# Three gated attention branches of a hybrid step: the factor gate over denominator moves from the outputs into the turning of the probabilities

## What was changed

Gate over denominator no longer multiplies the outputs. For branches two and three VectorE makes, for each head, a diagonal matrix of it, and TensorE turns a probability block by a product with that diagonal where it was a transpose against the identity. For the compressed branch VectorE multiplies the probabilities themselves. All three branches add up in one output bank per tile, and one VectorE operation multiplies it by silu(z). The turning of the coefficients, its copies, the three scalings and GpSimd's additions are gone.

```diff
...
-        scaled, coefT = sb("o_scaled", [P, 2, 3, 512]), sb("coef_T", [P, 2, 512])
+        weight = sb("softmax_weights", [P, 2, G, P])
         mx, neg = sb("row_max_cmp", [P, 2, H]), sb("neg_max_att", [P, 4, G])
-        den, coef = sb("den_att", [P, 2, 3, H]), sb("coef_att", [P, 2, 3, H])
+        den, coef = sb("den_att", [P, 2, 2, H]), sb("coef_cmp", [P, H])
...
                 def turn(n, some):
                     kind, i, br, hh = units[n]
-                    pe.wait_ge(p_ready, heads_done[n])
+                    if kind == "cmp":
+                        pe.wait_ge(cmp_weighted, i + 1)
+                    else:
+                        pe.wait_ge(weights_ready, heads_done[n] - i - 1)
                     for g, s, blocks in some:
                         if g >= 2:
                             wait_copied(pe, g - 2)
                         for x, (b, half) in enumerate(blocks):
-                            src = p[:, n % 2, 0, half * P:(half + 1) * P] if kind == "cmp" else p[:, n % 2, half, b * P:(b + 1) * P]
-                            last = nc.tensor.transpose(e.ps[:, 4 + g % 2, x * P:(x + 1) * P], src, e.ident)
+                            out = e.ps[:, 4 + g % 2, x * P:(x + 1) * P]
+                            if kind == "cmp":
+                                last = nc.tensor.transpose(out, p[:, n % 2, 0, half * P:(half + 1) * P], e.ident)
+                            else:
+                                last = mm(nc, out, p[:, n % 2, half, b * P:(b + 1) * P], weight[:, n % 2, half, :], True, True)
                         last.then_inc(t_done, 1)
-
-                def turn_coef(i, kind):
-
-                    g = closing[i, kind]
-                    pe.wait_ge(coef_ready, 3 * i + kind + 1)
-                    wait_copied(pe, g - 2)
-                    for hh in range(HG):
-                        for half in range(G):
-                            h = half * HG + hh
-                            c = coef[:, i % 2, kind, h:h + 1].broadcast_to([P, HD])
-                            last = mm(nc, e.ps[half * HD:(half + 1) * HD, 4 + g % 2, hh * P:(hh + 1) * P], c, e.ident, True, True)
-                    last.then_inc(t_done, 1)
 
                 def values(n):
                     kind, i, br, hh = units[n]
-                    q = 3 * i + (0 if kind == "cmp" else 1 + br)
-                    bank = 6 + q % 2
-                    if q >= 2 and hh == 0:
-                        pe.wait_ge(o_scaled, q - 1)
+                    bank = 6 + i % 2
+                    if kind == "cmp" and i >= 2:
+                        pe.wait_ge(o_joined, i - 1)
                     for g, s, blocks in groups[n]:
                         wait_copied(pe, g)
                         if kind == "cmp":
                             for h in range(HG):
                                 for half in range(G):
                                     last = mm(nc, e.ps[half * HD:(half + 1) * HD, bank, h * P:(h + 1) * P], A.vcd[:, half, h * HD:(h + 1) * HD],
-                                              pT[:, s, half * P:(half + 1) * P], True, True)
+                                              pT[:, s, half * P:(half + 1) * P], h == 0, False)
                             continue
                         for x, (b, half) in enumerate(blocks):
                             v = (384, 640)[br] + half * HD
                             last = mm(nc, e.ps[half * HD:(half + 1) * HD, bank, hh * P:(hh + 1) * P], A.kvrow[:, lows[n] + b, v:v + HD],
-                                      pT[:, s, x * P:(x + 1) * P], b == 0, b == counts[n] - 1)
+                                      pT[:, s, x * P:(x + 1) * P], False, br == 1 and b == counts[n] - 1)
                     last.then_inc(pv_done, 1)
...
-                    for f in fins[n]:
-                        turn_coef(*f)
...
-                                             accum_out=den[:, i % 2, br + 1, h:h + 1]).then_inc(p_ready, 1)
+                                             accum_out=den[:, i % 2, br, h:h + 1]).then_inc(p_ready, 1)
...
-                def copy_coef(i, kind):
-
-                    g, q = closing[i, kind], 3 * i + kind
-                    act.wait_ge(t_done, g + 1)
-                    if q >= 2:
-                        act.wait_ge(o_scaled, q - 1)
-                    nc.scalar.copy(coefT[:, q % 2, :], e.ps[:, 4 + g % 2, :]).then_inc(copied_act, 1)
...
-            @block.gpsimd
-            def _(pool):
-                link = make_link(pool, e.pool_step, e.pool_n)
-                for i in range(NTP):
-                    o = scaled[:, i % 2, 0, :]
-                    pool.wait_ge(o_scaled, 3 * i + 2)
-                    link(nc.gpsimd.tensor_tensor(o, o, scaled[:, i % 2, 1, :], ALU.add))
-                    pool.wait_ge(o_scaled, 3 * i + 3)
-                    link(nc.gpsimd.tensor_tensor(o, o, scaled[:, i % 2, 2, :], ALU.add))
-                    z = A.oT[:, :, i * P:(i + 1) * P]
-                    nc.gpsimd.tensor_tensor(z, z, o.rearrange("p (h t) -> p h t", h=HG), ALU.mult).then_inc(o_joined, 1)
...
-                def close(n):
-
-                    i, kind = closes[n]
-                    c = coef[:, i % 2, kind, :]
+                def head_weights(n):
+
+                    kind, i, br, hh = units[n]
+                    d = den[:, i % 2, br, hh::HG]
                     dve.wait_ge(p_ready, heads_done[n])
-                    if kind == 0:
-                        link(nc.vector.tensor_reduce(c, p[:, n % 2, 0, 0:H * NCP].rearrange("p (h n) -> p h n", h=H), AX.X, ALU.add))
-                        link(nc.vector.reciprocal(c, c))
-                    else:
-                        link(nc.vector.reciprocal(c, den[:, i % 2, kind, :]))
-                    last = nc.vector.tensor_tensor(c, c, A.gates[:, i, kind * H:(kind + 1) * H], ALU.mult)
-                    if kind == 0 and i == 0:
-                        link(last)
-                        last = nc.vector.tensor_scalar(c, c, e.F["valid"], None, ALU.mult)
-                    last.then_inc(coef_ready, 1)
-
-                def scale(i, kind):
-
-                    q = 3 * i + kind
-                    dve.wait_ge(pv_done, at["cmp", i, 0, 0] + 1 if kind == 0 else at["att", i, kind - 1, HG - 1] + 1)
-                    wait_copied(dve, closing[i, kind])
-                    if i >= 2 and kind == 0:
-                        dve.wait_ge(o_joined, i - 1)
-                    nc.vector.tensor_tensor(scaled[:, i % 2, kind, :], e.ps[:, 6 + q % 2, :], coefT[:, q % 2, :], ALU.mult).then_inc(o_scaled, 1)
+                    link(nc.vector.reciprocal(d, d))
+                    for g in range(G):
+                        h = g * HG + hh
+                        last = nc.vector.tensor_scalar(weight[:, n % 2, g, :], e.ident, A.gates[:, i, (1 + br) * H + h:(1 + br) * H + h + 1], den[:, i % 2, br, h:h + 1],
+                                                       ALU.mult, ALU.mult)
+                    last.then_inc(weights_ready, 2)
+
+                def cmp_weigh(n):
+
+                    i = units[n][1]
+                    ph = p[:, n % 2, 0, 0:H * NCP].rearrange("p (h n) -> p h n", h=H)
+                    dve.wait_ge(p_ready, heads_done[n])
+                    link(nc.vector.tensor_reduce(coef[:, :], ph, AX.X, ALU.add))
+                    link(nc.vector.reciprocal(coef[:, :], coef[:, :]))
+                    if i == 0:
+                        link(nc.vector.tensor_scalar(coef[:, :], coef[:, :], e.F["valid"], None, ALU.mult))
+                    link(nc.vector.tensor_tensor(coef[:, :], coef[:, :], A.gates[:, i, 0:H], ALU.mult))
+                    nc.vector.tensor_tensor(ph, ph, coef[:, :, None].broadcast_to([P, H, NCP]), ALU.mult).then_inc(cmp_weighted, 1)
+
+                def join(i):
+
+                    dve.wait_ge(pv_done, at["att", i, 1, HG - 1] + 1)
+                    z = A.oT[:, :, i * P:(i + 1) * P]
+                    nc.vector.tensor_tensor(z, e.ps[:, 6 + i % 2, :].rearrange("p (h t) -> p h t", h=HG), z, ALU.mult).then_inc(o_joined, 1)
...
-                    if n in closes:
-                        close(n)
-                    for f in fins[n] if n >= 0 else []:
-                        scale(*f)
+                    if n + 1 < len(units):
+                        if units[n + 1][0] == "cmp":
+                            cmp_weigh(n + 1)
+                        else:
+                            head_weights(n + 1)
+                    if n in joins:
+                        join(joins[n])
```

More of the change, by code:

```diff
@@ L901, in block_attn_prompt @@
     at = {u: n for n, u in enumerate(units)}
-    fins = {n: [] for n in range(len(units))}
-    for i in range(NTP):
[L904 to L911, removed]
+    joins = {at["att", i + 1, 0, 0] if i + 1 < NTP else len(units) - 1: i for i in range(NTP)}
     lows, counts, banks, before, small = [], [], [], [], 0
@@ L928, in block_attn_prompt @@
     jobs = {6 + 8 * j: j for j in range(2 * len(LATE_MODS))}
```

(12 more changed lines are left out.)

## The computation

```python
def masked_softmax(s, mask):
    s = jnp.where(mask, s.astype(F32), -jnp.inf)
    m = jnp.max(s, axis=-1, keepdims=True)
    ...
    p = jnp.exp(s - m)
    d = jnp.sum(p, axis=-1, keepdims=True)
    return p / jnp.where(d > 0, d, 1.0)

def nsa_attend_block(q, gates, qpos, kc, vc, ks_blk, vs_blk, kw, vw, wpos):
    ...
    p_c = masked_softmax(jnp.einsum('bqghd,bngd->bghqn', qg, kc) * scale, mask_c)
    o_c = jnp.einsum('bghqn,bngd->bqghd', p_c.astype(vc.dtype), vc)
    ...
    p_s = masked_softmax(jnp.einsum('bqghd,bgqkd->bghqk', qg, kg) * scale, mask_s)
    o_s = jnp.einsum('bghqk,bgqkd->bqghd', p_s.astype(vg.dtype), vg)
    ...
    p_w = masked_softmax(jnp.einsum('bqghd,blgd->bghql', qg, kw) * scale, mask_w)
    o_w = jnp.einsum('bghql,blgd->bqghd', p_w.astype(vw.dtype), vw)
    g = gates.reshape(b, qb, 3, NSA_KV_HEADS, NSA_HG, 1)
    o = g[:, :, 0] * o_c + g[:, :, 1] * o_s + g[:, :, 2] * o_w
    return o.reshape(b, qb, NSA_WIDTH).astype(q.dtype)
```

## The kernel as it stood

| | |
|---|---|
| time, median of 3 runs | 1922.9 us (1920.86 to 1923.11) |
| the profiled execution | 1922.46 us, span 1920.7 us |
| prompt attention | about 384 to 694 us |
| in these 310 us: TensorE matmuls busy | 287.98 us |
| VectorE / ScalarE / GpSimd busy | 160.47 / 152.60 / 27.95 us |

### One profiled run, no edit

How to read it: one execution, slowest core, us unless ns; L and a number is a source line. 1 busy time by engine, 2 the same in 40 slices (tenths; PEclk the granted TensorE clock), 3 DMA queues, 4 the chain that set the end, 5 groups by cost and what they waited for, 6 DMA issues and landing times. The chain is left out here.

```text
span 1920.7 us, 26264 instructions
## 1 busy us (share of the span) xinstructions
PE 1694.1 (88%) x11141; PEld 1246.4 (65%) x11141; DVE 710.6 (37%) x1189; ACT 570.3 (30%) x1097; POOL 340.9 (18%) x218
## 2 busy tenths in 40 slices
PE   4799678699999879999999858996999999998597
PEld 4345447466666659999988646783667875554385
DVE  2211101145555547660188733321410114444342
ACT  4001110155544443222245522321511111332221
POOL 1021000011100013331278623110000100000142
PEclk8899888799999989999989979997999999998699
DMA  9120282142111001111011262103010110002621
GB/s 335 40 76 1 77 200 68 33 147 80 54 45 45 2 6 44 45 45 45 26 34 34 70 187 87 66 36 117 22 44 23 44 40 5 21 25 68 231 88 60
DMA packets 116488, 130.39 MB, mean 68 GB/s; under 512 B 16614, under 2 KB 88728, under 8 KB 116244
## 3 DMA queue, kind: packets, MB, share of 16 engines
q1 hardware_dynamic: 116020, 128.62, 21.3%
q0 software_dynamic: 352, 0.10, 0.2%
HBM read 107.59 MB, written 23.18 MB: 68 GB/s over the span
## 5 line engine op out<-in xcount | busy, mean ns | idle before, releaser
L154 PE MATMUL banks<-h_T_rest,w_ssd_high 128*128 128x352 f32 x480 | 156.0, 325 | 0.0
L154 PE MATMUL banks<-h_T_high,w_ssd_high 128*128 128x352 f32 x480 | 155.8, 325 | 0.0
L154 PE MATMUL banks<-h_T_high,w_ssd_rest 128*128 128x352 f32 x480 | 155.2, 323 | 0.0
L154 PE MATMUL banks<-w_attn,h_T 128*128 128x408 f32 (+5 forms) x432 | 148.0, 546 | 0.0
L154 PEld LDWEIGHTS banks<-w_attn,h_T 128*128 128x128 f32 (+1 forms) x432 | 73.9, 183 | 73.0 <-issue 55.8
L1165 DVE TENSOR_REDUCE neg_max_att<-banks 128x1 f32<-128x640 f32 (+7 forms) x128 | 88.7, 701 | 83.7 <-PE banks L154 83.4
L154 PE MATMUL banks<-w_qkv,h_T 128*128 128x256 f32 (+1 forms) x576 | 116.4, 381 | 0.5 <-ACT h_T L2274 0.5
L154 PE MATMUL banks<-w_r,h_T 128*128 128x512 f32 (+1 forms) x320 | 116.4, 550 | 0.0
L154 PE MATMUL banks<-h_T,w_qkv 128*128 128x352 f32 x384 | 114.5, 459 | 0.0
L154 PEld LDWEIGHTS banks<-w_qkv,h_T 128*128 128x128 f32 (+1 forms) x576 | 98.3, 181 | 18.9 <-issue 3.9
L154 PE MATMUL banks<-out_even_w_high,mix_high 128*128 128x512 f32 (+1 forms) x216 | 87.7, 406 | 15.8 <-DVE out_even_w_rest L2063 10.9
(11 more groups left out here) (455 smaller groups left out, 3006.1 us busy)
## 6 DMA issues: line engine op xcount, KB each, us to landing
w_mod_late<-in_w_mod_dram SPq DMA_DIRECT2D x8, 2048.0 KB
w_ssd<-in_w_in_even_dram SPq DMA_DIRECT2D x20, 512.0 KB, 3.9
w_mod_rows<-in_w_mod_dram SPq DMA_DIRECT2D x4, 2048.0 KB, 20.2
w_qkv<-in_w_in_odd_dram SPq DMA_DIRECT2D x8, 1024.0 KB, 5.3
xin<-in_x_prompt_dram SPq DMA_DIRECT2D x8, 512.0 KB, 6.3
page_rows<-in_cache_nsa_dram SPq DMA_DIRECT2D x16, 256.0 KB, 2.7
cmp_w<-in_nsa_cmp_w_dram SPq DMA_DIRECT2D x8, 512.0 KB
silu_z_T<-in_state_ssd_dram SPq DMA_DIRECT2D x8, 512.0 KB, 4.2
```

Source lines behind the costliest of these rows:

```text
L154: return nc.tensor.matmul(out, lhsT, rhs, start=start, stop=stop, skip_group_check=True)
```

## Forecast, written ahead of the run

TensorE, busy 288 of about 310 us in prompt attention, mostly sets the time, with a ring close by. 56 - 25 - 12 - 5 + 6 = 20 us, a few more for the ring: 24 us slower, 1947 us (1933 to 1963).

## On the chip

Change in run time: +3.0%.

The changed kernel takes 1978.14 us (1976.8 to 1981.38) against 1921.88 us (1920.64 to 1923.11) on the same chip: 1.0295 times the time, 95% interval 1.0277 to 1.0313. It is slower by 56 us; 24 us were forecast.

A forecast was written before the change was run, and what follows sets the result against it.

The forecast's parts named there:

- The ring: Later query tiles: a second limit close to TensorE; the 32 large units grow by nearly 0.9 us each whatever the gaps.
- Products: Branches two and three: 528 turnings as products, 214 ns each, add 56 us to TensorE, 12 us of it in gaps.
- a product at a transpose's pace: Turning by diagonals: both records take 107 ns, the 56 us vanish, about 1900 us in all; chance of faster 0.08.
- Diagonals: VectorE before each turn: hidden behind the next scores in large units, maybe 0.2 us in each small one, some 6 us.
- Removals: Prompt attention: 384 records of coefficient turning, 25 us of TensorE, and about 5 us at the end go away.
- The end: Behind the last product: coefficient copy and two GpSimd operations go away, about 5 us.

## Looking back

### Why the prediction had the direction right and the size wrong

The main cause of the slowdown is that TensorE turns the probabilities by float32 products where it used transposes. With nothing but that exchanged, diagonals left out in both kernels, the attention stage grows from 303.3 to 348.8 us, 45.5 us. The diagonals add 21.1 us (348.8 to 369.9), and what the change removes gives 11.1 us back (314.4 to 303.3). 45.5 + 21.1 - 11.1 = 55.5 us, which is the whole growth of the stage; the kernel went from 1921.9 to 1978.1 us. The forecast was 1947 us, 1933 to 1963, or 24 us more, in the terms below. A unit here is two heads of a query tile; small units have up to four key blocks (tiles 0 to 3), large ones five to eight (tiles 4 to 7), 32 of each. The ring is what a unit passes through: a turned group, its copy, row maximum, exponentials, the next scores.

**Products: right in sum, with two sizes off that cancel.** The prediction held a product to be twice a transpose, 214 ns, hence 528 x 107 ns = 56 us more work, 12 us of it absorbed and some 4 us more for the ring: 48 us. Measured 45.5 us. A record (an instruction as the trace shows it, two to a product) was in fact busy for 120 ns, as the trace of before already had it for products of that shape (34.6/288); without diagonals the loads went from 56.3 us for 528 transposes to 125.5 us for 1056 records, 69 us more. But more was absorbed, 24 us: ahead of transposes the loads wait 9.7 + 9.5 us for bank copies, and ahead of products not at all, since a group now takes longer to turn than to copy. The ring came out as said: each large unit was to grow by nearly 0.9 us, and with products alone tiles 4 to 7 grew from 200.3 to 230.2 us, 0.93 us for each of their 32 units. Only 15.6 us fell on tiles 0 to 3. The other outcome that the prediction named, a product at a transpose's pace, did not come about: units of four blocks went from 3.32 to 4.28 us by the products alone.

**Diagonals: a step that was mis-sized, 6 us forecast, 21.1 us measured.** It was said that they hide behind the next scores in the 32 large units and may cost 0.2 us in each small one. The first half holds: with and without the diagonals the large units take the same to 0.1 us, but for the very last (0.85 us), and 19.9 us of the loss are in tiles 0 to 3. The second fails. In a four-block unit they cost 0.64 us (4.28 to 4.92 us with products, 3.32 to 3.96 us with transposes), and with products 0.8 us in the shortest. The reason is ScalarE's order: it copies the group turned last, then does both exponentials. With products and no diagonals, from the end of a turning to the end of the exponentials that is about 2.05 us (487.77 to 489.82 us), and TensorE has 2.30 us of other work meanwhile: 0.25 us of slack. In the changed kernel reciprocal and diagonals take 0.89 us (494.71 to 495.60 us). 0.89 - 0.25 = 0.64 us. The slack does not depend on how long a turning takes, which is why the cost is the same with products and transposes. The Trainium skill, "TensorE: Matmul & The Clock Gate", section "Architectural detail: the array is 16× 32×32, not 1× 128×128", says that ScalarE and VectorE work strictly first in, first out; the trace agrees, with the exponential at 493.26 us behind the copy at 492.78 us.

**Removals: the step that failed most, 30 us forecast, 11.1 us measured.** The prediction subtracted all 25 us of TensorE's coefficient turning (24 times eight products of two records each) and 5 us at the end. The end is near: from the last value products to the next block 5.8 us became 1.5 us, 4.3 us less, of which 0.9 us is the last turning itself (692.75 to 693.62 us). But with the compressed branch's weighing also left out, removals bring 17.9 us in all, so the 25 us within the stage were worth 17.9 - 4.3 = 13.6 us; the rest became waiting. Half of the turnings, 12.6 us, lay in tiles 0 to 3 and were worth 9.6 us there; the other half lay in tiles 4 to 7, where the scores of large units wait for exponentials anyway, and were worth 4.0 us. With neither products nor diagonals, TensorE's weight loads for the turnings wait 13.6 us for exponentials where they had waited 8.7 us, and its matmuls on masks wait 10.4 us where they had waited 5.6 us. And the weighing of the compressed probabilities, which stands between their exponentials and their turning, takes back 6.8 us (measured with transposes and no diagonals only); the prediction had no term for it.

**TensorE's clock: a term that the forecast did not have.** At the start of tile 1 the granted clock falls to 0.50 (1.2 GHz) from 412.9 to 419.7 us in the changed kernel; in the kernel before and in the one with products and no diagonals it stays at 1.00 there. The two turnings that begin there are followed by the next after 2.89 and 4.79 us, against 1.82 and 2.96 us without diagonals: 2.9 us more, where the diagonals cost 0.84 us in each of the later two-block units. About 1.2 us of the 21.1 us are thus the clock's, an estimate from these rows. With neither products nor diagonals the clock falls there too, which costs 2.6 us (2.72 and 4.18 us against 1.83 and 2.46 us when the weighing is left out). So at an even clock the products would have cost about 48 us and the removals brought about 14 us, also estimates. The order of the causes does not change.

So the misses are 19 us on removals, 15 us on diagonals, and -2.5 us on products, together 31.5 us of the 32 us between forecast and measurement. Both large ones come from the ring that the prediction itself had named: work removed from the busy engine was priced at its full length although the ring stood close behind, and work added on VectorE was not followed round it in the small units.

### What to carry to other kernels

A scale folded into a transpose turns it into a real product: count its records at the rate of that shape, here 240 ns against 107 ns for a float32 block, before counting what it saves elsewhere. Where an engine is over 90% busy (here 288 of 310 us) and a ring of other engines runs within a few tenths of a us beside it, write down the slack per unit: work added to the ring costs its length less the slack, and work taken off the busy engine is worth no more than the slack beyond it. Moving work from once per tile (three scalings) to once per head (two diagonals per unit) puts it into the ring 64 times, and here the 32 times in small units were paid for. A wait on the busy engine can also be followed by a lower clock and then cost more than its length: compare the granted clock of the same tile in both kernels before a difference is put down to the work.

### What the runs showed of the hardware

- A float32 product with 128 stationary and 128 moved columns shows as two load and matmul pairs, 120 ns each; a float32 transpose of the same block as one, 107 ns (56.3/528).
- With products against the identity, halving the moved columns left a record's load at 119 ns (125.5/1056); halving the stationary ones left 107 ns. Neither operand's width alone sets the pace, and what does is open. The Trainium skill, "TensorE: Matmul & The Clock Gate", section "LDWEIGHTS (loading the stationary operand)", gives a load's time as columns / 1.2, thus an estimate of 107 ns for 128 columns and 53 ns for 64. The transposes' 107 ns agree; the loads of 64 columns with 128 moved ones came to 107 ns too, twice the estimate, so the measurement decides, and something else than the load's width held them.
- The value products of this kernel, also 64 stationary and 128 moved columns, run at 56.4/1056 = 53 ns a record in the same traces. They write the two halves of the output partitions in turn, where the products with 64 stationary columns always wrote the first half. That this is the difference was not tried.
- TensorE's granted clock was 0.50 (1.2 GHz) from 412.9 to 419.7 us of the changed kernel, right behind waits of 0.41 and 0.66 us, and 1.00 (2.4 GHz) before and after. Eight records of turning took 2.07 us in it and 1.16 us at 1.00; sixteen value records took 1.98 and 1.09 us. With neither products nor diagonals it fell behind a wait of 1.20 us at the same place; with products alone, behind one of 0.93 us, it did not. Without the weighing and its wait it did not fall either; how the two hang together was not tried further.
